# Hybrid HGRN2, attention and expert step: features as 128k+p, attention rebuilt, wider gate and up products

### What is the reference?

```python
for l in range(DEPTH):                       # 2
    sh1, sc1, g1, sh2, sc2, g2 = split(silu(cvec) @ ada_w[l] + ada_b[l], 6)
    h = rmsnorm(x, norm1_w[l]) * (1 + sc1) + sh1
    x = x + g1 * (hgrn_mixer(h) if l == 0 else attention(h))
    h = rmsnorm(x, norm2_w[l]) * (1 + sc2) + sh2
    x = x + g2 * moe(h)
y = rmsnorm(x, final_norm_w)

def moe(h):    # 64 experts, D_EXPERT = 256, top 6 of each token
    hid = silu(einsum('nd,edf->nef', x, w_gate)) * einsum('nd,edf->nef', x, w_up)
    routed = einsum('nef,efd->nd', hid * combine[:, :, None], w_down)
    return routed + (silu(x @ ws_gate) * (x @ ws_up)) @ ws_down
```

### What does the change do?

- Feature 128k+p is now on partition p in chunk k. Loads of the projection, router, shared and modulation weights go by "(k p)". What was read with a step of K = 8 elements (`k::K`) as the stationary operand in `combine`, `shared_down`, `project_out` and the transposes of x is read contiguously. The gate and up weights of the experts keep the layout 8p+k, so `gather` now reads its stationary operand `h_tok` with a step of 8 bf16 elements, where it read 128 in a row.
- `gate_up` multiplies gate and up in one matmul of 512 moving columns.
- The result of each layer's last pair is combined from one fp32 copy, 8 matmuls of the program, in place of three bf16 parts.
- Attention: all four groups of scores have buffers of their own, and the transposed probabilities and their PSUM banks are doubled; the order of projections, scores and transposes is another.
- The final norm is applied after the transposes, with one factor for each token; four half modulation parts go from the recurrence to after layer 0's experts and to layer 1's front. Bias and norm vectors are loaded as rows and turned on TensorE.

```diff
-            return src.rearrange("(p k) n -> p k n", p=P)
+            return src.rearrange("(k p) n -> p k n", p=P)
...
-                            ins = mm(psum[:, k // 2, (k % 2) * NT:(k % 2 + 1) * NT], late[:, h, k::K], src[:, h],
+                            ins = mm(psum[:, k // 2, (k % 2) * NT:(k % 2 + 1) * NT], late[:, h, k * P:(k + 1) * P], src[:, h],
...
-                        ins = mm(psum[:, k // 2, (k % 2) * NT:(k % 2 + 1) * NT], ws_dn[:, c, k::K], sh_hidT[:, c],
+                        ins = mm(psum[:, k // 2, (k % 2) * NT:(k % 2 + 1) * NT], ws_dn[:, c, k * P:(k + 1) * P], sh_hidT[:, c],
...
-                                ins = mm(psum[:, 6 + half, i * 2 * SLOTS:(i + 1) * 2 * SLOTS], h_tok[:, part, a, 4 * half + i],
+                                ins = mm(psum[:, 6 + half, i * 2 * SLOTS:(i + 1) * 2 * SLOTS], h_tok[:, part, a].rearrange("p k q -> p (k q)")[:, 4 * half + i::K],
                                          hots[:, a], a == 0 and part == 0, a == 1 and part == 2)
...
-            def combine(M, j, last=False):
+            def combine(M, j):
 
                 for k in range(K):
                     for part in range(3):
-                        ins = mm(psum[:, k // 2, (k % 2) * NT:(k % 2 + 1) * NT], y[:, j, part, k::K],
-                                 onehot_t[:, j].rearrange("p a t -> p (a t)"), False, False)
-                    if last and k % 2:
+                        mm(psum[:, k // 2, (k % 2) * NT:(k % 2 + 1) * NT], y[:, j, part, k * P:(k + 1) * P],
+                           onehot_t[:, j].rearrange("p a t -> p (a t)"), False, False)
+
+            def combine_last(M, n):
+
+                pe.wait_ge(M.y_high, n * 2 + 2)
+                pe.wait_ge(M.y_low, n + 1)
+                for k in range(K):
+                    ins = mm(psum[:, k // 2, (k % 2) * NT:(k % 2 + 1) * NT], y32[:, k * P:(k + 1) * P], hot32, False, False)
+                    if k % 2:
                         ins.then_inc(M.done, 1)
...
                 for k in range(K):
-                    for w in range(2):
-                        for e in range(2):
-
-                            at = slice(SPACE * e, SPACE * (e + 1))
-                            ins = mm(psum[at, 4, w * F:(w + 1) * F], xg[:, j, k, at],
-                                     ring[:, j, 2 * e + w, k * F:(k + 1) * F], k == 0 and w == 0, k == K - 1)
+                    for e in range(2):
+
+                        at = slice(SPACE * e, SPACE * (e + 1))
+                        ins = mm(psum[at, 4, :].rearrange("p (w f) -> p w f", w=2), xg[:, j, k, at],
+                                 ring[:, j, 2 * e:2 * e + 2, k * F:(k + 1) * F], k == 0, k == K - 1)
                 ins.then_inc(M.gu, 1)
...
-            norm_sums(4)
-            for n in range(4):
-                for i in range(4):
-                    k = 4 * (n % 2) + i
-                    h_chunk(4, k)
-                    ins = pe.transpose(psum[:, n, i * P:(i + 1) * P], hT[:, k, (n // 2) * T:(n // 2 + 1) * T], ident)
-                ins.then_inc(yt_ps, 1)
+            for i in range(2):
+                token_rows(i)
+                token_sums(i)
+            token_sums(2)
+            token_rows(3)
+            token_sums(3)
+            token_rows(2)
```

More of the change, by code:

```diff
@@ L161, in build @@
         assert sc.at <= WORDS - 4 * P
+        hot32 = sc(NT)
+        y32 = y[:, 1, 0:2].rearrange("p i d -> p (i d)").bitcast(F32)
         h_rest = xg
@@ L297, in build @@
         stages = [("ada", l, j, half) for l, j in parts[:2] for half in range(2)]
-        halves = [("ada", l, j, half) for l, j in parts[2:9] for half in range(2)]
+        halves = [("ada", l, j, half) for l, j in parts[2:8] for half in range(2)]
         for b, _, _, count in ROUNDS:
@@ L311, in ada_rounds @@
                 first += count
-            assert finished == 9
+            assert finished == 8
         stages0 = len(stages)
-        stages += [("ada", 1, j, half) for j in (3, 4) for half in range(2)]
+        stages += [("ada", 1, j, half) for j in (2, 3, 4) for half in range(2)]
         stages += [("qkv", n) for n in range(6)]
         stages += [("ada", 1, 5, half) for half in range(2)]
-        qkv0 = stages0 + 4
+        qkv0 = stages0 + 6
         def stage_source(what):
@@ L329, in stage_source @@
                 src = io["na_w_qkv"][0, :, what[1] * BLOCK:(what[1] + 1) * BLOCK]
-            return src.rearrange("(p k) n -> p k n", p=P)
-        rooms = [(n - stages0 + 3) % 5 for n in range(stages0)] + [5, 6, 3, 4, 0, 1, 2, 3, 4, 0, 7, 8]
+            return src.rearrange("(k p) n -> p k n", p=P)
+        rooms = [(n - stages0 + 3) % 5 for n in range(stages0)] + [5, 6, 3, 4, 0, 1, 2, 3, 4, 0, 1, 2, 7, 8]
         room_sem = [r if r < 7 else r - 2 for r in rooms]
@@ L375, in build @@
         ]
-        assert (len(small) + 1) * 16 == SMALL and len(lb_router) * 16 == ROUTE
+        assert len(small) * 16 == SMALL and len(lb_router) * 16 == ROUTE
         @block.sync
@@ L425, in stream_experts @@
                 return more
[L427 to L431, removed]
+            for n in range(5):
                 load_stage(n)
@@ L482, in _ @@
                       .then_inc(bias_in, 16)
[L483 to L489, removed]
+            for n in range(2, 5):
+                sp.wait_ge(*block_used(qkv0 + n - 4))
+                load_stage(qkv0 + n + 1)
+            sp.wait_ge(*block_used(qkv0 + 2))
             sp.dma_start(late, io["na_w_o"][0].rearrange("(c p) d -> p c d", p=P)).then_inc(late_in, 16)
-            sp.wait_ge(sc_ps, 4)
             sp.wait_ge(sc_sb, 4)
+            sp.wait_ge(tr_ps, 4)
+            sp.wait_ge(cache_out, 32)
             load_stage(qkv0 + 6)
@@ L707, in pair_step @@
                 copy(hidT[:, j].rearrange("p c t -> p (c t)"), psum[:, 5, 0:2 * P]).then_inc(M.t_sb, 1)
-                if not last:
-                    hots_turned(M, n + 1, 1 - j)
+                if last:
+                    copy(hot32, onehot_t[:, j].rearrange("p a t -> p (a t)"))
+                    act.wait_ge(M.y_ps[0], n + 1)
+                    copy(y32[:, 0:BLOCK], psum[:, 6, :]).then_inc(M.y_high, 2)
+                    act.sem_inc(M.y_mid, 2)
+                    return
+                hots_turned(M, n + 1, 1 - j)
                 for half in range(2):
@@ L752, in _, with exps, values_out, prompt_turned @@
                 copy(ckT[:, 4 * n:4 * n + 4], psum[:, 4 + n, :].rearrange("p (k t) -> p k t", t=P)).then_inc(tr_sb, 1)
+            def exps(g):
+                act.wait_ge(sc_pr, g + 1)
+                for n in range(4):
+                    ins = act.activation(S_pr[:, g, n], psum[:, 6 + n // 2, (n % 2) * P:(n % 2 + 1) * P], ACT.Exp,
+                                         bias=neg_max[:, g, 4 + n:5 + n], accum_out=row_sum[:, g, 4 + n:5 + n])
+                ins.then_inc(pr_exp, 1)
+                act.wait_ge(sc_sb, g + 1)
+                for n in range(4):
+                    ins = act.activation(S_lat[:, g, n], S_lat[:, g, n], ACT.Exp, bias=neg_max[:, g, n:n + 1],
+                                         accum_out=row_sum[:, g, n:n + 1])
+                ins.then_inc(p_exp, 1)
+            def values_out(n):
+                act.wait_ge(proj, 10 + n + 1)
+                copy(va[:, :, (n - 4) * BLOCK:(n - 3) * BLOCK], psum[:, 2 * (n % 2):2 * (n % 2) + 2, :])\
+                    .then_inc(unit_free[n % 2], 1)
+            def prompt_turned(g):
+                act.wait_ge(pt_ps, g + 1)
+                if g >= 2:
+                    act.wait_ge(oa_ps, g - 1)
+                copy(PT[g % 2][:, 8:12].rearrange("p n t -> p (n t)"), psum[:, 2 + 4 * (g % 2), :]).then_inc(pt_pr, 1)
+            def heads_out(g):
+                act.wait_ge(oa_ps, g + 1)
+                copy(oTa[:, 2 * g:2 * g + 2].rearrange("p k t -> p (k t)"), psum[:, 3 + 4 * (g % 2), :])\
+                    .then_inc(oa_sb, 1)
+            for g in range(3):
+                exps(g)
+            values_out(4)
+            exps(3)
             for n in range(2):
@@ L758, in _ @@
                .then_inc(cache_out, 16)
-            def exps(g):
-                j = g % 2
-                act.wait_ge(sc_pr, g + 1)
-                for n in range(4):
[L765 to L782, removed]
+            values_out(5)
             act.wait_ge(unit_free[0], 8)
@@ L785, in _ @@
             act.dma_start(io["out_cache_v"][0, 0].rearrange("s h d -> s (h d)"), va[:, 0]).then_inc(cache_out, 16)
[L786 to L790, removed]
+            prompt_turned(0)
+            for g in range(1, 4):
+                prompt_turned(g)
+                heads_out(g - 1)
             heads_out(3)
@@ L795, in _, with weighted @@
             experts(1)
[L798 to L807, removed]
+            def weighted(i):
+                for k in (2 * i, 2 * i + 1):
+                    copy(hT[:, k], xT[:, k], scale=norm_w[:, 4, k:k + 1]).then_inc(h_done[0], 1)
+            act.activation(lb_t[:, 0:1], eps, ACT.Sqrt)
```

(151 more changed lines are left out.)

118 lines of the change are left out of this document (71 added, 47 removed).

### What does the profiler show before the change?

One profiled execution on the slowest core, in us unless ns is written; L12 is line 12 of the kernel. 1 busy time (PEld: TensorE's weight loads), 2 busy tenths in 40 slices (PEclk: granted clock), 3 DMA queues, 4 the chain that ended last, 5 costly groups with the idle time before them and its releaser, 6 DMA issues.

```text
span 1537.5 us, 30930 instructions
## 1 busy us (share of the span) xinstructions
PE 1487.5 (97%) x13231; PEld 1058.5 (69%) x13231; DVE 463.2 (30%) x953; ACT 437.5 (28%) x1089; POOL 3.2 (0%) x17
## 2 busy tenths in 40 slices
PE   5999999999999999999999998999999999999996
PEld 3868669676766667676757858776767666676764
DVE  2244451522222222222223143612222222222224
ACT  2134331323232222223222031322232322222233
POOL 0000000000000000000000000000000000000000
PEclk8999999999999999999999999999999999999997
DMA  9976579489999999999998038559999999999970
GB/s 355 396 266 227 226 275 368 187 339 394 406 395 407 383 416 386 404 403 395 406 405 244 0 138 312 208 220 397 390 407 397 404 399 390 405 397 400 403 303 29
DMA packets 101443, 510.55 MB, mean 332 GB/s; under 512 B 11256, under 2 KB 19600, under 8 KB 52240
## 3 DMA queue, kind: packets, MB, share of 16 engines
q1 hardware_dynamic: 97440, 506.57, 83.5%
q10 hardware_dynamic: 3952, 3.24, 0.6%
HBM read 506.65 MB, written 3.15 MB: 332 GB/s over the span
## 4 chain that ended last, share of the span: by engine, by line
PE 93%; DVE 2%; ACT 2%; DMA 1%; SPq 1%; issue 0%; ACTq 0%; DVEq 0%
PE psum L1276 90%; PE psum L1603 1%; DMA arena<-in_hgrn_w_in 1%; SPq L387 1%; ACT arena L541 1%; DVE arena L829 0%; PE psum L1485 0%; ACT arena L770 0%; PE psum L1753 0%; DVE arena L831 0%; DVE arena L1170 0%; ACT arena L564 0%; DVE arena L1166 0%; ACT L552 0%; DVE arena L1244 0%
## 5 line engine op out<-in xcount | busy, mean ns | idle before, releaser
L1276 PE MATMUL psum<-arena 128*64 128x256 f32 (+10 forms) x12948 | 1456.5, 335 | 28.5 <-DVE arena L1170 6.8
L1276 PEld LDWEIGHTS psum<-arena 128*64 128x64 f32 (+3 forms) x12948 | 1028.5, 135 | 450.6 <-issue 240.4
L541 ACT ACTIVATE arena<-psum 128x512 bf16<-128x512 f32 (+5 forms) x546 | 195.9, 385 | 413.0 <-PE psum L1276 318.2
L1166 DVE TENSOR_TENSOR arena<-psum,arena 128x512 f32<-128x512 f32 x128 | 88.1, 688 | 315.8 <-ACT arena L541 315.8
L541 ACT ACTIVATE arena<-arena 128x512 bf16<-128x512 f32 (+1 forms) x144 | 87.6, 619 | 111.6 <-DVE arena L1166 109.0
L1170 DVE TENSOR_TENSOR arena<-arena 128x512 bf16<-128x512 f32 x128 | 88.7, 693 | 98.1 <-ACT arena L541 98.1
L703 ACT ACTIVATE arena<-psum 128x256 f32<-128x256 f32 x64 | 24.6, 385 | 299.0 <-PE psum L1276 299.0
L1159 DVE SCALAR_TENSOR_TENSOR arena<-arena,psum 128x256 f32<-128x256 f32 x64 | 30.8, 481 | 261.9 <-ACT arena L703 261.9
L1149 DVE COPY arena<-psum 128x192 f32<-128x192 f32 x128 | 39.8, 353 | 95.9 <-PE psum L1276 95.9
L874 DVE SCALAR_TENSOR_TENSOR arena<-psum,arena 128x128 f32<-128x128 f32 x64 | 17.8, 344 | 62.0 <-PE psum L1276 62.0
L548 ACT ACTIVATE arena<-arena 128x512 f32<-128x512 f32 x20 | 12.3, 629 | 72.8 <-DVE arena L874 71.8
(11 more groups left out here) (142 smaller groups left out, 293.5 us busy)
## 6 DMA issues: line engine op xcount, KB each, us to landing
arena<-in_moe_w_gate SPq DMA_DIRECT2D x64, 2048.0 KB, 9.7
arena<-in_moe_w_up SPq DMA_DIRECT2D x64, 2048.0 KB, 14.2
arena<-in_moe_w_down SPq DMA_DIRECT2D x64, 2048.0 KB, 11.0
arena<-in_ada_w SPq DMA_DIRECT2D x24, 2048.0 KB, 12.7
arena<-in_hgrn_w_in SPq DMA_DIRECT2D x10, 2048.0 KB, 13.6
arena<-in_na_w_qkv SPq DMA_DIRECT2D x6, 2048.0 KB, 16.9
arena<-in_hgrn_w_out SPq DMA_DIRECT2D x1, 4096.0 KB, 13.9
arena<-in_na_w_o SPq DMA_DIRECT2D x1, 4096.0 KB, 13.7
```

Source lines behind the costliest of these rows:

```text
L541: return act.activation(out, in_, ACT.Copy, **kw)
L1166: dve.tensor_tensor(y_rest[:, at], psum[:, 6 + half, :], y[:, j, 0, at], ALU.subtract)\
L1276: return pe.matmul(out, lhsT, rhs, start=start, stop=stop, skip_group_check=True, **kw)
```

### How fast was the old version?

| stretch of the profiled execution, us | what runs | length | TensorE busy | granted clock | DMA GB/s |
|---|---|---|---|---|---|
| 0 to 30 | start | 30 | 16.22 | 0.92 | 356 |
| 30 to 350 | modulation, recurrence, first experts | 320 | 311.44 | 0.99 | 289 |
| 380 to 840 | experts of layer 0 | 460 | 454.87 | 1.00 | 390 |
| 870 to 930 | projections, attention | 60 | 55.38 | 1.00 | 88 |
| 930 to 990 | attention, projection out | 60 | 57.60 | 0.98 | 305 |
| 1040 to 1500 | experts of layer 1 | 460 | 460.00 | 1.00 | 390 |
| 1500 to 1520 | last pair | 20 | 15.78 | 0.83 | 3 |
| 1520 to 1538 | final norm, output | 18 | 7.77 | 0.69 | 59 |

### Did it help?

New time over old: 1.0157, so slower.

The changed kernel takes 1565.24 us (median of 4 runs, 1563.67 to 1566.19) where the kernel before takes 1541.57 us beside it: a ratio of 1.0157, with a 95% interval of 1.0143 to 1.0171. It is slower by 24 us. The profiled execution has a span of 1561.9 us, 24.4 us longer than before.

What follows compares the result with a forecast made beforehand. TensorE was taken to set the end, through the interval between its instructions over 64 pairs. 1541 + 132 - 51 gave 1622 us, or 1714 us with gather at 119 ns; predicted 1635 us, range 1530 to 1712 us.

Steps and rivals of the forecast that it cites:

- the gains of the rest: All changes except gather's stepped loads, from combine to the final norm and attention: together 51 us less.
- The largest term: Gather's 3072 matmuls: stepped weight loads have nothing to hide behind, 43 ns more each, adding 132 us.
- The upper end: Gather's interval rises to combine's 119 ns: 224 us added, 1714 us for the kernel.
- What combine gains by reading in a row: Combine's 1536 matmuls come perhaps every 110 ns instead of 119 with short loads: 14 us less.
- The rival way: Gather: a stepped bf16 load costs nothing under 96 columns, so gains stand alone, about 1490 us; chance of faster 0.18.
- Gate and up of 512 columns: Experts' gate and up products: the wider form gains nothing the profile rows show; 5 us allowed.
- Projections out and shared down in a row: Projections out and shared down: their stepped fp32 operands give back some 10 us.
- The last pair of each layer: Last pair in two layers: no 3.2 us wait for the bf16 parts and a shorter combine, 7 us.
- The final norm: End of the kernel: leaves about 10 of the 23 us from 1514 us to the end.
- Attention: Attention: can close at most the 7 us in which TensorE stands still there; 5 us taken.
- The modulation work only moves: Moved modulation work: it only moves, with no gain or loss counted.

### Why was the prediction wrong?

The prediction said 1635 us with a range of 1530 to 1712 us; it was 1565.24 us. The range held it and the direction was right, but the size was 94 us forecast against 24 us measured. Two terms were too large and partly made up for each other: the loss in gather (132 us or more said, 53 to 56 us measured) and the gains of the rest (51 us said, 28 to 30 us measured).

**The main cause, as measured.** The new order of the features leaves the experts' weights in their old layout, so gather must pick every eighth bf16 element of the activations as the stationary operand. Its 3072 matmuls went from 46.4 to 64.6 ns each. With gather alone put back to reading in a row the changed kernel took 1512.3 us, 52.9 us less; with the step alone put into the kernel before, that took 1594.75 us, 55.5 us more than the 1539.26 us of the kernel before beside it. The rest of the change gives back 28 to 30 us. The step's cost less this gain leaves the 24 us that were measured.

**Where the step costs (right in place, wrong in size).** The largest term said that gather has nothing to hide a longer load behind, and that 43 ns more of load (139 against 96 ns, start to end) would be 43 ns more of time for each matmul: 132 us. This is the step that failed: it cost 18 ns a matmul, 53 to 56 us in all. The duration of a load in the records is not the time that it holds the queue up. Loads overlap each other: in gather after the change a load lasted 157 ns while one followed another every 64.6 ns. Half of the weight loads in one pair's gather of the changed kernel (count, busy us, mean ns):

```profile
L1320 PEld LDWEIGHTS psum<-arena 128*128 128x128 bf16 x24 | 1.5, 157 | 0.0
```

So the duration rose by 61 ns (from 96) and the interval by 18 ns. With gather reading every fourth element the loads lasted 19 ns longer than in a row (114 against 95 ns), and the matmuls came only 0.5 ns later. The upper end, gather at combine's 119 ns, which also drew the forecast above its sum of 1622 us, rested on taking combine's interval for that of its loads. It was not: combine has 256 columns to stream, and came every 116.3 ns with loads in a row and every 116.8 ns with loads in steps.

**What combine gains by reading in a row.** I took 14 us. With combine alone put back to steps of 8 the changed kernel took 1564.93 us against 1565.24 us: nothing. A load that can follow the last one after 64.6 ns is hidden under a matmul that comes every 116 ns. The 119 ns of the kernel before was an average that the two last pairs had raised; the other 1488 matmuls came every 116.9 ns.

**The rival way.** It was that a stepped bf16 load costs nothing under 96 columns, its longer duration in combine being only the longer matmul beside it, with about 1490 us. It fell, and so did its reason: in combine, under the same 256 columns, loads lasted 96 ns in a row and 142 ns in steps. But half of it is true: loads do hide, up to the length of the matmul. Here they outlast its 46 ns by 18 ns, and the kernel with gather in a row, 1512 us, shows what the time would have been had they not.

**Gate and up of 512 columns.** Said 5 us; with 256 columns again the changed kernel took 1567.49 us, so the width gives 2.3 us, under half of what was allowed. The reason given was right in kind: 111 ns for 256 columns and 229 ns for 512 showed no gain in width.

**Projections out and shared down in a row.** Said 10 us. In layer 1's projection out the interval went from 240 ns (34.1 us for 142 records) to 220 ns (29.2 us for 133), 2.6 us for its 128 records. The loads of fp32 in steps of 32 bytes filled 33.0 us there (141 of them) and those in a row 24.7 us (131), so here, unlike in combine, the longer load seems to come out at the end; no run changed this alone. The stretch of 216 matmuls that holds layer 0's projection out went from 39.5 to 36.4 us, and the 32 records of the shared down products from 8.0 to 7.2 us in each layer. Together that is 7.2 of the 10 us.

**The last pair of each layer.** Said 7 us in both together, from no more waiting and a shorter combine. The wait fell from 3.22 to 0.88 us and, in layer 0, from 3.57 to 0.88 us: 5.0 us. The combine took 5.3 us before and 3.7 us after (4.1 and 3.7 us in layer 0), which is 2.0 us more, and 7.0 us with the waits, as said. But it isn't shorter in itself: 16 fp32 records take 3.7 us, where 24 bf16 ones at 117 ns would take 2.8 us. What helps is the clock, granted at 0.50 through the 5.3 us of the last combine before and at 1.00 through the 3.7 us after. That part of the number was luck.

**The final norm.** Said 10 us. From the end of that last wait to the end of the span it is 6.8 us less (23.3 to 16.6 us). 1.6 us of this is the combine, so the norm and the output got 5.1 us shorter (18.0 to 12.9 us), half of what was said.

**Attention.** Said 5 us, as TensorE stood still for 7 us. Its idle time fell by 5.2 us, as said. The stretch got 10.3 us shorter, since TensorE's busy time fell by 5.1 us too: 2.6 us of it is the projection out, 2.0 us is the form with 128 columns and 64 weights (9.6 to 7.6 us for 96). That form stood behind 4.2 us of waits before and behind none after, and the granted clock around it was 0.93 before and 1.00 after; no run tells which of the two made it shorter.

**The modulation work only moves.** Right: it has 768 matmuls and 47.8 us before, 47.6 us after. One part of it (two halves, 4 us) left the first 313 us for the stretch between the layers, so that the first part of the span got 6.8 us shorter, and the 8.4 us of the middle are net of those 4 us. The gains measured piece by piece, with the projection out counted once, are 0 + 2.3 + 7.2 + 7.0 + 5.1 + 7.7 = 29.3 us, which is what the rest of the change gave back as a whole.

### What carries over to other kernels?

A layout that makes one operand contiguous makes another stepped. Count the matmuls on both sides and the columns each streams: the stepped stationary operand belongs under the long matmul and not under the short one. In bf16 with a step of 8 it was free under 256 columns and cost 18 ns under 96. Measure it for other types: in fp32 with the same step the matmuls of 256 columns came every 240 ns against 220 ns in a row. Never take the start-to-end time of a weight load for its cost; compare the intervals of the matmuls, and the interval of the whole loop rather than the busy time of one group, which showed 13 us for the wider product that was worth 2.3 us.

### What did the runs show of the hardware?

- A stationary operand of 128 bf16 columns read in steps of 2 bytes (in a row), 8, 14 and 16 bytes, under matmuls of 96 columns, gave 46.4, 46.9, 57.7 and 64.6 ns from one to the next. The same step of 16 bytes under 256 columns changed the matmul by less than 1 ns (116.3 to 116.8 ns).
- The Trainium skill, page "TensorE: Matmul & The Clock Gate", section "Weight-path perf modes — Fast Weight Load (FWL) and DoubleRow", has the fast load of 128 weights that aren't fp32 on for packed and for strided reads. No run here shows which mode a load is in; but gather's matmuls kept their pace with a step of 4 elements (46.9 against 46.4 ns) and not with one of 7 or 8.
- Step 7 is neither as quick as step 4 nor as slow as step 8 (57.7 ns between 46.9 and 64.6 ns), so the cost is graded and not a clash of a power of two. What sets it stays open; half a nanosecond for each 16-byte line that the operand touches fits both points and was tried at no third.
